# Dilated attention: keys, bias tables, P and values kept lane by lane inside groups of 64 keys

**Profiler page.** The page is one execution under the profiler, slowest core; times in us unless marked ns, Lnnn a source line. Parts: engine busy times, 40 slices in busy tenths (PEclk is TensorE's granted clock), DMA queues, the critical chain, the costliest instruction groups (busy, mean ns, idle before and its releaser), DMA issues. The chain is left out here.

```text
span 4305.1 us, 104115 instructions
## 1 busy us (share of the span) xinstructions
PE 3847.1 (89%) x38254; PEld 3284.6 (76%) x38254; DVE 2669.1 (62%) x7710; ACT 1750.6 (41%) x4443; POOL 404.6 (9%) x674
## 2 busy tenths in 40 slices
PE   3699999999979999999967788878787888799999
PEld 2588888888868888888833687878787778688887
DVE  2366666666655445454422687868677778777776
ACT  2233333333321111111111687868677778533332
POOL 0000000000000000000000232323232323000000
PEclk7799999999989999999987899999899999899999
DMA  6454354344466555555589857464645564566665
GB/s 128 116 172 145 127 173 144 134 165 144 143 197 192 165 138 147 144 142 151 137 201 258 270 124 211 102 199 101 175 134 164 136 175 133 174 242 239 242 241 186
DMA packets 505190, 722.17 MB, mean 168 GB/s; under 512 B 29615, under 2 KB 402223, under 8 KB 494672
## 3 DMA queue, kind: packets, MB, share of 16 engines
q1 hardware_dynamic: 504848, 717.52, 56.3%
HBM read 383.67 MB, written 337.94 MB: 168 GB/s over the span
## 5 line engine op out<-in xcount | busy, mean ns | idle before, releaser
L485 PE MATMUL p_ps<-p_w_hi,p_h_hi 128*128 128x512 f32 (+1 forms) x3072 | 1145.9, 373 | 22.4 <-DVE p_w_lo L767 20.9
L485 PE MATMUL p_ps<-p_w_lo,p_h_hi 128*128 128x512 f32 (+1 forms) x3072 | 1123.2, 366 | 0.0
L485 PE MATMUL p_ps<-p_w_hi,p_h_lo 128*128 128x512 f32 (+1 forms) x3072 | 1121.9, 365 | 0.0
L1296 ACT ACTIVATE att_p<-att_p,att_o 128x256 f32<-128x256 f32 (+2 forms) x1728 | 733.1, 473 | 217.7 <-DVE att_o L1355 202.9
L1355 DVE CUSTOM_DVE_ANT_0 att_p<-att_ps_s,att_bias 128x256 f32<-128x256 f32 (+2 forms) x1488 | 628.9, 511 | 136.5 <-PE att_ps_s L1232 106.8
L485 PEld LDWEIGHTS p_ps<-p_w_hi,p_h_hi 128*128 128x128 f32 x3072 | 581.8, 189 | 116.5 <-issue 18.5
L485 PEld LDWEIGHTS p_ps<-p_w_hi,p_h_lo 128*128 128x128 f32 x3072 | 581.6, 189 | 97.9
L485 PEld LDWEIGHTS p_ps<-p_w_lo,p_h_hi 128*128 128x128 f32 x3072 | 582.5, 190 | 91.3
L1267 PE MATMUL att_ps_o<-att_v,att_p_low 128*64 128x65 f32 x6528 | 472.8, 235 | 13.4 <-issue 13.3
L1267 PE MATMUL att_ps_o<-att_v,att_p_high 128*64 128x65 f32 x6528 | 473.8, 235 | 11.3 <-issue 11.3
L1267 PEld LDWEIGHTS att_ps_o<-att_v,att_p_low 128*64 128x64 f32 x6528 | 440.2, 149 | 29.8 <-issue 12.8
(11 more groups left out here) (112 smaller groups left out, 5307.4 us busy)
## 6 DMA issues: line engine op xcount, KB each, us to landing
scratch_qk<-p_staging SPq DMA_DIRECT2D x72, 1024.0 KB, 5.6
out_o<-scratch_o SPq DMA_DIRECT2D x144, 396.0 KB, 5.6
att_qk_a<-scratch_qk SPq DMA_DIRECT2D x12, 4096.0 KB, 21.8
scratch_o<-att_o SPq DMA_DIRECT2D x24, 1056.0 KB
scratch_o<-att_o SPq DMA_DIRECT2D x48, 528.0 KB
p_x<-x SPq DMA_DIRECT2D x48, 512.0 KB, 4.8
scratch_h_t<-p_h_hi SPq DMA_DIRECT2D x48, 512.0 KB, 5.6
scratch_h_t<-p_h_lo SPq DMA_DIRECT2D x48, 512.0 KB, 6.4
```

The source lines that it names most:

```text
L485: ins = pe.matmul(ps[c][:, 0:width[c]], a[s][:, k, :], b[:, k, cols], start=(k == 0 and n == 0), stop=(k == KC - 1 and n == 2))
L1296: ins = act.activation(at, at, ACT.Exp, bias=o[n % BUFS][:, (2 * q + i) % STRETCH, PW + e:PW + e + 1], scale=-1.0)
```

**Old kernel.**

| what | value |
|---|---|
| time, median of 3 runs | 4310.55 us (4297.26 to 4313.89) |
| the profiled execution | 4306.89 us, span 4305.1 us |
| PE / PEld busy | 3847.1 us (89%) / 3284.6 us (76%) |
| DVE / ACT / POOL busy | 2669.1 us (62%) / 1750.6 us (41%) / 404.6 us (9%) |
| DMA | 505190 packets, 722.17 MB, mean 168 GB/s |
| L1355, DVE, bias into P, 256 columns (+2 forms) | x1488, busy 628.9 us |
| L1296, ACT, exponent (+2 forms) | x1728, busy 733.1 us |

**Reference program.**

```python
PATTERNS = ((128, 1), (512, 4), (2048, 16))
qr, kr, vr = to_residue(q), to_residue(k), to_residue(v)   # (B, L, dil, H, Dh) -> (B, dil, L, H, Dh)
rel = c - BLOCK - a                                        # key minus query, inside the class
band = jnp.abs(rel) <= half                                # half = 64 in all three patterns
bias = rel_bias[t5_bucket(rel * dil)]
s = einsum(qb, kb) * scale + bias
s = where(mask, s, NEG); lse = logsumexp(s); p = exp(s - lse[..., None])
o = einsum(p, vb)                                          # sums over the keys, in whatever order they stand
wts = softmax(stack(lses), axis=0)                         # merges the three patterns
attn = einsum('pbsh,pbshd->bshd', wts, stack(outs)) * silu(g_attn)
y = x + concat([attn, four * silu(g_four)]) @ w_out
```

**Modification.** The keys of a dilation 4 or 1 class are given to TensorE in groups of 64: inside a group lane by lane (4 lanes of 16 keys, or 16 lanes of 4 keys), the groups in order. The bias table is turned to the same order by GpSimd. VectorE then reads and writes 256 (or 192) columns that lie side by side, and P stays in that order. The scratch memory of the values of these two dilations gets the shape pair, 64 rows, class, group, 130 numbers, with the rows in the same lane order; the stores go by pair of heads (6 for each dilation and tile, where there were 5 and 8), and the loads fetch even and odd groups into the lower and upper 64 partitions. Every loaded piece is one row of 130 numbers, where before one partition's chunks followed each other in memory. Dilation 16 stays as it was.

```diff
-                scratch[f"v{dil}{n}"] = [PAIRS, P, dil, value_chunks(seq // dil), PW]
+                scratch[f"v{dil}{n}"] = ([PAIRS, P, dil, value_chunks(seq // dil), PW] if dil == LANES else
+                                         [PAIRS, REACH, dil, seq // dil // REACH, PW])
...
-                    pool.tensor_copy(half_of[:, 1, :].rearrange("p (h s j) -> p h s j", h=NH, s=shared),
-                                     half_of[:, 0, :].rearrange("p (h j s) -> p h s j", h=NH, s=shared)
+                    pool.tensor_copy(half_of[:, 1, :].rearrange("p (g s j) -> p g s j", s=shared, j=REACH // shared),
+                                     half_of[:, 0, :].rearrange("p (g j s) -> p g s j", s=shared, j=REACH // shared)
...
+                    if dil < LANES:
+                        n = REACH // shared
+                        row, at = lane // dil * n, first // n
+                        for a in range(PAIRS):
+                            sp.dma_start(to[a, row:row + n, res, at:at + P // n, :].rearrange("n g c -> g n c"),
+                                         have[:, a, :]).then_inc(stored[s], 16)
                         continue
-                    per = P // shared
-                    edge = REACH // shared
-                    at = (first * shared + REACH) // P
-                    sp.dma_start(to[:, REACH + sub_:P:step_, res, at, :].rearrange("a p c -> p a c"),
-                                 have[0:edge]).then_inc(stored[s], 16)
-                    n = shared - 1
-                    if dil == 1:
-                        for a in range(PAIRS):
-                            sp.dma_start(to[a, sub_:P:step_, res, at + 1:at + 1 + n, :].rearrange("p n c -> n p c"),
-                                         have[edge:P - edge, a, :]).then_inc(stored[s], 16)
-                    else:
-                        for i in range(n):
-                            sp.dma_start(to[:, sub_:P:step_, res, at + 1 + i, :].rearrange("a p c -> p a c"),
-                                         have[edge + i * per:edge + (i + 1) * per]).then_inc(stored[s], 16)
-                    sp.dma_start(to[:, sub_:REACH:step_, res, at + 1 + n, :].rearrange("a p c -> p a c"),
-                                 have[P - edge:P]).then_inc(stored[s], 16)
...
-        return lanes[:, :, at:at + self.w // shared]
+        return lanes[:, :, at:at + self.w // shared].rearrange("p s (g j) -> p g s j", j=REACH // shared)
...
         if lo == 0:
-            loads.append((to[0:REACH, :, 0, :], have[REACH:P, :, 0, :]))
-        if hi == self.n_c - 1:
-            loads.append((to[0:REACH, :, hi - lo, :], have[0:REACH, :, hi, :]))
-        a, b = lo + (lo == 0), hi + (hi < self.n_c - 1)
-        run = lambda x: x.rearrange("p r n c -> p r (n c)")
-        return loads + [(run(to[:, :, a - lo:b - lo, :]), run(have[:, :, a:b, :]))]
+            loads.append((to[0:REACH, :, 0, :], have[:, :, 0, :]))
+        for r in range(self.n_r):
+            a, b = max(lo, 1), hi + 1
+            loads.append((to[0:REACH, r, a - lo:b - lo, :], have[:, r, 2 * a - 1:2 * b - 2:2, :]))
+            b = min(b, last)
+            loads.append((to[REACH:P, r, a - lo:b - lo, :], have[:, r, 2 * a:2 * b - 1:2, :]))
+        return loads
...
-                    dve.tensor_tensor_reduce(u.in_order(p[q % RING][:, i, e, 0:u.w]),
-                                             u.by_lane(ps_s[q % 2][e][:, 2 * P * i:2 * P * i + u.w]),
-                                             u.by_lane(bias[:, u.d, e, :], u.lo), -1.0, -3 * NEG, ALU.add, ALU.min,
+                    dve.tensor_tensor_reduce(p[q % RING][:, i, e, 0:u.w], ps_s[q % 2][e][:, 2 * P * i:2 * P * i + u.w],
+                                             bias[:, u.d, e, u.lo:u.lo + u.w], -1.0, -3 * NEG, ALU.add, ALU.min,
                                              o[n % BUFS][:, (2 * q + i) % STRETCH, PW + e:PW + e + 1]).then_inc(biased, 1)
```

More of the change, by code:

```diff
@@ L242, in project @@
     stored = [S("stored0"), S("stored1")]
-    n_stores = 1 if half == 0 else 1 + sum(2 + (PAIRS if dil == 1 else LANES // dil - 1) for dil in DILS)
+    n_stores = 1 if half == 0 else 1 + sum(2 if dil == LANES else PAIRS for dil in DILS)
     banks_t = 2
@@ L382, in store_v @@
                 for dil in DILS:
[L383 to L389, removed]
-                        continue
@@ L405, in store_v @@
-                    sp.dma_start(to[:, sub_:REACH:step_, res, at + 1 + n, :].rearrange("a p c -> p a c"),
-                                 have[P - edge:P]).then_inc(stored[s], 16)
+                    to, shared, res = dram[f"v{dil}{name}"], LANES // dil, lane % dil
+                    if dil < LANES:
[4 more added lines that the diff above has]
+                                         have[:, a, :]).then_inc(stored[s], 16)
+                        continue
@@ L408, in turn_lines @@
+                    for n in (0, REACH):
+                        at = n if value_chunks(seq // dil) == 1 else first + n + REACH
+                        sp.dma_start(to[:, at % P:at % P + REACH, res, at // P, :].rearrange("a p c -> p a c"),
+                                     have[n:n + REACH]).then_inc(stored[s], 16)
             def turn_lines(t):
@@ L971, in queries @@
         return lanes[:, :, at:at + P // shared, :]
[L973 to L984, removed]
 class Stretch:
@@ L1012, in value_loads @@
         to = v[:, 0:self.n_r * (self.n_m + 1), :].rearrange("p (r n) c -> p r n c", r=self.n_r)
+        last = self.n_c - 1
         loads = []
-        if lo == 0:
-            loads.append((to[0:REACH, :, 0, :], have[REACH:P, :, 0, :]))
-        if hi == self.n_c - 1:
-            loads.append((to[0:REACH, :, hi - lo, :], have[0:REACH, :, hi, :]))
-        a, b = lo + (lo == 0), hi + (hi < self.n_c - 1)
-        run = lambda x: x.rearrange("p r n c -> p r (n c)")
-        return loads + [(run(to[:, :, a - lo:b - lo, :]), run(have[:, :, a:b, :]))]
+        if self.dil == LANES:
+            a, b = lo + (lo == 0), hi + (hi < last)
+            run = lambda x: x.rearrange("p r n c -> p r (n c)")
+            loads.append((to[0:REACH, :, 0, :], have[REACH:P, :, 0, :]))
+            loads.append((to[0:REACH, :, hi - lo, :], have[0:REACH, :, hi, :]))
+            return loads + [(run(to[:, :, a - lo:b - lo, :]), run(have[:, :, a:b, :]))]
+        if lo == 0:
+            loads.append((to[0:REACH, :, 0, :], have[:, :, 0, :]))
[5 more added lines that the diff above has]
+        return loads
     def unused_rows(self, v):
```

**Forecast.** Attention was taken as bound by TensorE, VectorE and ScalarE together, near their limits. The only counted gain was 3%, 25 us, on dilation 1 and 4 steps (about 850 us), projection nothing; forecast 4285 us, range 4215 to 4345.

**Effect.** Run time stayed within half a per cent, up by 0.38%.

The changed kernel took 4321.81 us (median of 21 runs, 4309.23 to 4339.28), the kernel before 4305.48 us in the runs beside it (21 runs, 4292.41 to 4313.89). The ratio is 1.0038, with a 95% interval from 1.0028 to 1.0049: slower by some 16 us, where 4285 us, 20 us less than these runs of the kernel before, had been forecast.

What follows compares the result with a forecast made beforehand.

Steps and rivals of the forecast that it cites:

- One stepped instruction costs 625 ns and will cost 420.: VectorE's write of P in attention: 256 columns take 625 ns stepped and were put at 420 ns dense.
- Little of VectorE's gain lies on the path: Dilation 1 and 4 steps: perhaps 150 us less VectorE busy time, but ScalarE close behind leaves 3%, 25 us.
- the step of 2.95 us: Attention step in which ScalarE was put at about 2.7 us, 1.96 us of it four exponents at 256 columns.
- Dilation 16 has VectorE free and is no faster: Dilation 16 writes densely, VectorE busy 17.45 us of 25, yet its window holds 477 matmuls against 513 in dilation 1.
- The value loads add packets: Value loads in 520-byte pieces: some 70,000 more packets, no cost given, with DMA share 0.35 and loads three stretches ahead.
- The strongest way to the other side: Dilation 1 scores reading keys in runs of 4: if 40% longer, 58 us more over 144 steps, kernel about 4350 us.
- The projection gains and loses nothing.: Projection ahead of attention: bound by TensorE, its stores keep their piece size, so it was put at no gain.

**Why the prediction was wrong.**

The changed kernel was forecast at 4285 us, some 20 us faster than before, and came out 16 us slower, at a ratio of 1.0038 (1.0028 to 1.0049). The step that failed is the one that put the new value loads at nothing.

**The main cause.** The new loads of the values took back more than the dense write gave. (The dense write is VectorE's part of the change alone: it reads and writes 256 or 192 columns side by side.) With the dense write alone the kernel took 0.9910 of the time before (0.9891 to 0.9929, 39 us less); with the keys in groups of 64 added it took 0.9922 (0.9907 to 0.9937); with the values' new storage and loads on top, which is the whole change, 1.0038. That last step is 0.0116, 50 us. Two cuts in the loads make it: for each stretch (16 blocks of queries, some 24 us) of sequence a some 2,050 to 2,100 pieces of 520 bytes, where there were 192 to 512 pieces that held most of the bytes in 3640 or 8320 at a time, and one load for partitions 0 to 63 and one for 64 to 127 in place of one for all. Put onto the dense write with the old memory order, the small pieces alone gave 0.9973, the half loads alone 0.9998, both 1.0026 (1.0013 to 1.0039). The new storage and loads with the old order of keys gave 1.0016 (1.0003 to 1.0028), so to within the intervals those two cuts account for the whole loss. The runs were made on several chips, each beside the kernel before; on one chip the step from old to new loads, taken with the old keys, was 0.9922 to 1.0016.

**How a load that nobody waits for costs time.** The values are loaded two stretches, nearly 50 us, before they are read, and TensorE waited for no DMA of them in either trace. TensorE's own program comes over the same DMA engines. In attention, before, the 16 engines' share was over 0.9 for 621 us and under 0.1 for 570 us of 1290: a burst of stores and loads in each stretch, then nothing. The changed loads made the bursts longer, 683 us in all. Its pieces, 16 KB each, one every 6.3 us, come in the bursts as well as between them. In one stretch, in windows of 2.5 us that match to 0.1 us of TensorE's busy time up to that point, the kernel with dense write, new keys and old loads had the DMA share at 0.68 and TensorE busy 0.75 us in the next window; the changed kernel had it at 1.24, then 0.83, and TensorE busy 0.00 us, and its piece of program landed 1.7 us later. Over attention TensorE's idle time was 161 us with the old loads and 206 us in the changed kernel, and the granted clock, which falls to half (1.2 GHz) around such pauses, stood there for 194 and for 240 us, by estimate 20 us of work lost (two matmuls of a score start 214 ns apart there, 121 ns at full clock). That the stalls are those of the program rests on two counts: 62 of the 65 pauses ahead of a score end 1.0 to 2.2 us after a 16 KB piece of the instruction queue has landed, though such pieces come only every 6.3 us, and 61 of their 64 distances are multiples of 256 instructions. That data on the engines makes the piece late is borne out by this: no piece that began to move after 2 us at a DMA share under 0.6 was followed by such a pause (0 of 81), and at a share over 0.9 half of 121 were. What holds the piece up inside the engines is not shown: the trace has when it moved, not when it was asked for.

**Step by step.**

- "One stepped instruction costs 625 ns and will cost 420." Right: 420 ns for 256 columns and 352 for 192.
- "Little of VectorE's gain lies on the path; with ScalarE close behind, 25 us." The sign was right, the size too small: the dense write alone gave 39 us (ratio interval 0.9891 to 0.9929, 30 to 47 us). VectorE's busy time fell by 114 us in the changed kernel, where 150 had been put. The misread term is ScalarE. Its four exponents in 1.96 us were taken for its own speed; they followed VectorE's results, one every 0.49 us, and when those came every 0.35 us they took 1.71 us. Back-to-back instructions of one engine can still be paced by another. And the step of 2.95 us, in which ScalarE seemed to have room, was a mean that held TensorE's pauses; the median step of dilation 1 took 2.7 us before.
- "Dilation 16 has VectorE free and is no faster, so VectorE is not the limit." The reading was right, a stretch of a took 24.0 us at dilation 16 and 24.1 to 24.2 us at 4 and 1, but it set no floor for the others: with the dense write alone dilation 16 stayed at 24.2 us and the other two fell to 22.4 us. What kept dilation 16 longer there was the wait for program and the clock, not a limit inside the steps: 3.3 us of pauses over 0.8 us a stretch against 2.3, and 4.9 us at half clock against 2.1.
- "The value loads add packets, but the DMA share is 0.35 and they run three stretches ahead." This is the step that failed and turned the sign: a cost put at nothing that was 50 us. 0.35 is the mean of 25 us of dilation 1. Cut in three, the same window of the kernel before has a share of 0.06, then 0.99 for 8 us in which TensorE is busy 6.05 us, then 0.01 (PE, PEld, DVE, ACT, POOL busy, then granted clock, DMA share and GB/s):

```profile
2950.00:2964.50 14.50, 13.78 (x326) 12.73 (x323) 13.21 (x49) 12.64 (x29) 5.55 (x10) 0.99 0.06 21
2964.50:2972.50 8.00, 6.05 (x139) 5.66 (x138) 6.51 (x25) 6.64 (x15) 4.37 (x8) 0.90 0.99 274
2972.50:2975.00 2.50, 2.50 (x58) 2.43 (x56) 2.14 (x9) 1.95 (x5) 0.00 (x0) 0.64 0.01 3
```

  The number of packets was near (57,793, forecast 70,000), and nobody waited for the values. What was missing is who else uses the engines in the busy part: TensorE's own program.
- "The strongest way to the other side: scores in runs of 4 numbers are 40% longer, 58 us." They were longer by less than half that: two matmuls of 256 columns started 143 ns apart, not 122, which is 17%, and TensorE's busy time rose from 1061 to 1079 us. The time did not follow: 1.0000 (0.9986 to 1.0015) with the keys alone on the kernel before, and 0.9922 against 0.9910 with the dense write. TensorE's idle time shrank by about as much, from 183 to 161 us. (The forecast of 4285 us and these 58 us make 4343 us, where about 4350 was written.)
- "The projection gains and loses nothing." Right, attention's first odd step ended at 2397 and 2395 us.

The Trainium skill bears on the half loads. "SBUF — State Buffer", section "Door 1: The DMA port swizzle", says that a transfer into 64 partitions reaches half of the 16 ports, in either half of the array; and under "Can I just issue two DMAs to hit both halves?" that two loads, one for each half, do not make up for it. The runs agree: cutting only the main loads in two, at the same piece length, moved the ratio from 0.9910 to 0.9998, and the pieces of 8320 bytes of dilation 1 took 638 ns on average where they had taken 495 ns. No run here looked at the ports themselves.

**What stays open.** The loads of the changed kernel in long pieces over all partitions were not tried with its order of keys. The one attempt at long pieces, the changed kernel with even and odd groups apart in memory, kept the half loads and put dilation 4 at a DMA share of a quarter; at 1.0020 (1.0007 to 1.0032) it says little of what a good layout would give. Whether the intact gain of the dense write (0.991) can be had in a kernel with the right order therefore remains to be shown, though the kernel with dense write and keys (0.9922) differs from it only in where the values lie. That program is fetched late because of the loads follows from timing and counts; no run moved the loads away from the fetches, or made the program shorter, to see the pauses go.

**What to carry to other kernels.**

Read the DMA share in short windows at the start of each stage before calling transfers free: a mean of 0.35 over 25 us was 0.99 for eight of them, and in a long unrolled program the instructions of the busiest engine travel there too. A reordering that makes compute denser should keep the loads as they were if it can, here long pieces over all 128 partitions in one transfer; in this kernel the loads' shape was worth more (50 us) than the instruction that was improved (39 us). And before an engine behind the improved one is called the next limit, look at whether its instructions follow those of the first at the same pace.

**What the runs showed of the hardware that was not expected.**

- A wait for "issue" in the middle of a group of matmuls was the program running out: 54 such pauses of 2.4 us on average ahead of scores, 128 us of the kernel before, at distances of a multiple of 256 instructions, and 43 spells at half clock.
- A piece of 16 KB of program that began to move after 2 us at a DMA share under 0.6 never made TensorE wait (0 of 87 before, 0 of 81 in the changed kernel); at a share over 0.9 it did in 44 and 50% of the cases.
- Cutting a load into two halves of the partitions, with nothing else changed, cost 0.0088 (38 us) on top of the dense write; some 2,050 to 2,100 small pieces a stretch in place of 192 to 512, over all partitions, 0.0063 (27 us).
- The small pieces that cost 27 us with a fast VectorE cost 0.0008 (interval 0.9997 to 1.0019 of the time) on the kernel before. Why is not shown; the two were measured on different chips, and the kernel before had TensorE waiting on the slower VectorE and ScalarE as well.
- A matmul of f32r that streams 256 columns in runs of 4 numbers takes about 71 ns, in runs of 16 or 64 about 60 ns (half of 143 and 120, two running side by side).
